# Prompt attention with tokens on the partitions, row maxima and transposing transfers, in a hybrid decoder step on eight cores

### Which function is being tuned?

```python
u = rmsnorm(x, norm_g)
proj = u @ w_in                                   # 1024 -> 8704 columns
lx, lg, sb, scg, sh, sg, q, qg, mg = jnp.split(proj, SPLIT_POINTS, axis=-1)
# branch C: 4 heads of 128, memory keys and values of 256 tokens
s = jnp.einsum('bthd,bmhd->bhtm', qh, mem_k)
p = jax.nn.softmax(s * (1.0 / math.sqrt(XA_HEAD_DIM)), axis=-1)
o = jnp.einsum('bhtm,bmhd->bthd', p, mem_v).reshape(bn, t, XA_WIDTH)
z_c = (o * jax.nn.silu(qg)) @ xa_wo
y = (g_a * z_a + g_b * z_b + g_c * z_c) @ w_out
```

### Which lines change?

In `attend` each block of 512 prompt tokens is handled as four tiles of 128 tokens on the partitions against 256 memory tokens in the columns. The keys are stored with the factor -1/sqrt(128). VectorE takes the minimum of each row of these negated scores, ScalarE does four exponentials of 256 columns, each with its row's bias and an accumulated sum, VectorE takes the reciprocal of the sums and scales the four tiles, and one transposing transfer on SyncE's queue turns the probabilities so that the memory tokens are on the partitions for the product with the values. The products of ones for the sums, the logarithm and exponential on the sums, the spreading transfers and one multiplication by the spread reciprocal go. Ahead of the first tile there are 72 products of ones in place of one (`WARM` was not used before), and 4, 4 and 3 filling products behind the first tiles in place of 5, 5, 3 and 2. There are 10 weight buffers in place of 8, and 2 + 2 probability buffers in place of 4 with 2 for the spread reciprocals. The scheduler is given a table of landing times for the first transfers, and all entries of SHIFT are new (left out here), so the order of the work differs throughout.

```diff
-WARM = 96
-FILL = (5, 5, 3, 2)
+WARM = 72
+ARRIVE = {
+    "sp": (5.0, 5.2, 9.5, 13.8, 16.8, 20.2, 23.1, ...),
+    "pool": (9.1, 13.1, 16.4, 19.5, 22.8, 26.2, ...),
+}
+FILL = (4, 4, 3)
...
-                eng.dma_start(out=out, in_=in_).then_inc(sems[semkey], 16)
+                if turn:
+                    eng.dma_start(out=out, in_=in_, transpose=True).then_inc(sems[semkey], 16)
...
+                if start < 58.0 and landed[q]:
+                    fin = max(fin, landed[q].pop(0))
...
-        NW = 8
+        NW = 10
-        m_rb = [alloc(f"rb{i}", 512, F32) for i in range(2)]
...
-        G.pe([lambda e: e.matmul(warm.ap[:, 0:128], onesb, onesb, start=True, stop=True) for _ in range(1)], 7.0, ...
+        G.pe([lambda e: e.matmul(warm.ap[:, 0:128], onesb, onesb, start=True, stop=True) for _ in range(WARM)], 7.0, ...
...
-            G.dve(lambda e: e.tensor_copy(kT, ps.ap.rearrange("p (k t) -> p k t", k=4)), 1024, ...
+            G.dve(lambda e: e.tensor_scalar(out=kT, in0=ps.ap..., scalar1=-SCALE, scalar2=None, op0=ALU.mult), 1024, ...
...
-                def s1(mc, ps=ps, c0=c0):
-                    return lambda e: e.matmul(ps.ap[:, mc * 512:(mc + 1) * 512], kT[:, hd, mc * 128:(mc + 1) * 128],
-                                              og[:, hd, c0:c0 + 512], start=True, stop=True)
-                G.act(... e.activation(out=pe_.ap, in_=ps.ap, func=AF.Exp, scale=SCALE), 1024, ...
-            G.pe([... e.matmul(psd.ap[32 * tb:32 * tb + 32, 0:512], onesb[:, 0:32], pp(pes[tb])[:, mc, :], ...
-                  for mc in range(2) for tb in range(4)], 0.5, ...
-            G.act(lambda e: e.activation(out=rd, in_=psd.ap, func=AF.Ln), 512, ...
-            G.act(lambda e: e.activation(out=rd, in_=rd, func=AF.Exp, scale=-1.0), 512, ...
-                G.dma("sp", [(... rb_.ap[32 * r:32 * r + 32, :], rd[32 * tb:32 * tb + 32, :]) for r in range(4)], 262144, ...
-                G.dve(... tensor_tensor(out=pe_.ap.bitcast(F32), in0=ps2.ap, in1=sg_.ap[:, c0:c0 + 512], op=ALU.mult), 512, ...
-                G.dve(... tensor_tensor(out=og[:, hd, c0:c0 + 512], in0=pe_.ap.bitcast(F32), in1=rb_.ap, op=ALU.mult), 512, ...
+                G.pe([... e.matmul(ps.ap[:, i * 256:(i + 1) * 256], og[:, hd, c0 + i * 128:c0 + (i + 1) * 128],
+                                   kT[:, hd, :], start=True, stop=True) for i in range(4)], 0.45, ...
+                G.dve(... tensor_reduce(out=as_.ap[:, 0:4], in_=ps.ap.rearrange("p (i m) -> p i m", i=4), op=ALU.min), 1024, ...
+                for i in range(4):
+                    G.act(... activation(out=pe_.ap[:, i * 256:(i + 1) * 256], in_=ps.ap[:, i * 256:(i + 1) * 256], func=AF.Exp,
+                        scale=-1.0, bias=as_.ap[:, i:i + 1], accum_out=as_.ap[:, 4 + i:5 + i]), 256 + 225, ...
+                G.dve(... reciprocal(out=as_.ap[:, 4:8], in_=as_.ap[:, 4:8]), 4, ...
+                for i in range(4):
+                    G.dve(... tensor_scalar(out=pe_.ap[:, i * 256:(i + 1) * 256], in0=..., scalar1=as_.ap[:, 4 + i:5 + i], ...), 256, ...
+                G.dma("sp", [(pt_.ap as "p (k t) -> p k t", pe_.ap as "p (k t) -> p k t", k=8)], 262144, ..., turn=True)
+                G.pe([... e.matmul(ps2.ap as (i t), vb[:, mc, hd * 128:(hd + 1) * 128], pp()[:, mc], ...) for mc in range(2)], 0.45, ...
+                G.dve(... tensor_tensor(out=og[:, hd, c0:c0 + 512], in0=ps2.ap, in1=sg_.ap[:, c0:c0 + 512], op=ALU.mult), 512, ...
```

More of the change, by code:

```diff
@@ L34 @@
 LEAD = 3
-WARM = 96
-FILL = (5, 5, 3, 2)
+WARM = 72
+ARRIVE = {
+    "sp": (5.0, 5.2, 9.5, 13.8, 16.8, 20.2, 23.1, 26.6, 29.8, 33.2, 36.2, 39.3, 42.4, 45.8, 48.8),
+    "pool": (9.1, 13.1, 16.4, 19.5, 22.8, 26.2, 29.4, 33.4, 36.9, 40.1, 43.4, 47.0),
+}
+FILL = (4, 4, 3)
 RS = 1.0 / math.sqrt(1024)
@@ L129, in op, with dma @@
         self._done((key, st.cnt), reads, writes)
-    def dma(self, key, semkey, pairs, reads, writes, stores):
+    def dma(self, key, semkey, pairs, reads, writes, stores, turn=False):
         st = self.streams[key]
@@ L140, in run @@
             for out, in_ in pairs:
-                eng.dma_start(out=out, in_=in_).then_inc(sems[semkey], 16)
+                if turn:
+                    eng.dma_start(out=out, in_=in_, transpose=True).then_inc(sems[semkey], 16)
+                else:
+                    eng.dma_start(out=out, in_=in_).then_inc(sems[semkey], 16)
         st.ops.append(run)
@@ L217 @@
 class Task:
-    __slots__ = ("i", "eng", "dur", "fns", "reads", "writes", "prio", "hs", "tset", "npred", "succ", "pf", "dma", "preds", "start", "gate", "etset", "xgate", "stores", "key")
+    __slots__ = ("i", "eng", "dur", "fns", "reads", "writes", "prio", "hs", "tset", "npred", "succ", "pf", "dma", "preds", "start", "gate", "etset", "xgate", "stores", "key", "turn")
 SHIFT = {
[12 rows of a table removed]
-    "kv.pool": 8.5, "kv.pe": 13, "kv.act": -10.5, "kv.sp": 29, "kv.dve": 89.5, "gates0.pe": 14, "gates0.act": 48, "rec0.act": -20.5,
[59 rows of a table removed]
[9 rows of a table added]
+    "x18.pool": -1, "x18.dve": -1, "x18.pe": -12, "states.sp": 17, "states.dve": 10.5, "states.act": 11.5, "states.pool": 50,
[62 rows of a table added]
 }
@@ L389, in pool, with dma @@
         return self._add("pool", dur, [fn], reads, writes, prio)
-    def dma(self, q, pairs, nbytes, reads, writes, prio, sem, stores=False):
-        t = self._add(q, (0.65 if q == "pool" else 0.45) * len(pairs), None, reads, writes, prio, dma=(pairs, nbytes, sem))
+    def dma(self, q, pairs, nbytes, reads, writes, prio, sem, stores=False, turn=False):
+        t = self._add(q, (0.65 if q == "pool" else 1.3 if turn else 0.45) * len(pairs), None, reads, writes, prio, dma=(pairs, nbytes, sem))
         t.stores = stores
+        t.turn = turn
         return t
@@ L428, in run @@
         dmafree = {"pool": 0.0, "sp": 0.0}
+        landed = {q: list(v) for q, v in ARRIVE.items()}
         curset = None
@@ L528, in run @@
                     sem = h.ring.sem + str(h.phys)
-                S.dma(t.eng, sem, [(o() if callable(o) else o, i() if callable(i) else i) for o, i in pairs], reads, writes, t.stores)
+                S.dma(t.eng, sem, [(o() if callable(o) else o, i() if callable(i) else i) for o, i in pairs], reads, writes, t.stores, t.turn)
             else:
@@ L639, in build_program @@
         m_sgs = alloc("sgs", 4 * TS, BF16)
+        m_as = [alloc(f"as{i}", 8, F32) for i in range(2)]
         ident, identb, onesb, pT, dv, stat = m_ident.ap, m_identb.ap, m_ones.ap, m_pT.ap, m_dv.ap, m_stat.ap
@@ L715, in build_program @@
         warm = Handle(PS, 1)
-        G.pe([lambda e: e.matmul(warm.ap[:, 0:128], onesb, onesb, start=True, stop=True) for _ in range(1)], 7.0, [m_ones.t], [warm.tok], -300)
+        G.pe([lambda e: e.matmul(warm.ap[:, 0:128], onesb, onesb, start=True, stop=True) for _ in range(WARM)], 7.0, [m_ones.t], [warm.tok], -300)
         G.act(lambda e: e.activation(out=stat[:, 120:121], in_=cst[:, 1:2], func=AF.Ln), 1, [m_cst.t], [m_stat.tok("pre")], -300, LN)
@@ L1042, in kv @@
             G.pe([tr(hd, mc) for hd in range(4) for mc in range(2)], 1.5, [m_kvo[0].t, m_ident.t], [ps.tok], P)
-            G.dve(lambda e: e.tensor_copy(kT, ps.ap.rearrange("p (k t) -> p k t", k=4)), 1024, [ps.tok], [m_kT.t], P)
+            G.dve(lambda e: e.tensor_scalar(out=kT, in0=ps.ap.rearrange("p (k t) -> p k t", k=4), scalar1=-SCALE, scalar2=None, op0=ALU.mult),
+                  1024, [ps.tok], [m_kT.t], P)
         qs = m_qs.ap
         m_sg = [side("sg", 8256, TT, BF16)]
-        m_pe = [side(f"pe{i}", 12384 + i * 2048, 1024, BF16) for i in range(4)]
-        m_rd = Mem("rd", PERM, 512, F32)
-        sgring, pering, rbring = ring("sg", m_sg), ring("pe", m_pe), ring("rb", m_rb, True)
+        m_pe = [side(f"pe{i}", 12384 + i * 2048, 1024, BF16) for i in range(2)]
+        m_pt = [side(f"pt{i}", 16480 + i * 2048, 1024, BF16) for i in range(2)]
+        sgring, pering, ptring, asring = ring("sg", m_sg), ring("pe", m_pe), ring("pt", m_pt, True), ring("as", m_as)
         t_og = [[m_og.tok(f"og{hd}_{i}") for i in range(5)] for hd in range(4)]
@@ L1081, in attend @@
             P += 6.79
-            pes = [Handle(pering) for _ in range(4)]
-            rd = m_rd.ap
-            pp = lambda pe_: pe_.ap.rearrange("p (k t) -> p k t", k=2)
-            for tb, pe_ in enumerate(pes):
+            for tb in range(4):
                 c0 = tb * 512
-                P1 = P + tb * 5
+                P1 = P + tb * 8.55
                 G.tag = f"att{hd}{tb}"
-                ps = Handle(PS)
-                def s1(mc, ps=ps, c0=c0):
-                    return lambda e: e.matmul(ps.ap[:, mc * 512:(mc + 1) * 512], kT[:, hd, mc * 128:(mc + 1) * 128],
-                                              og[:, hd, c0:c0 + 512], start=True, stop=True)
-                G.pe([s1(mc) for mc in range(2)], 0.45, [m_kT.t, t_og[hd][tb]], [ps.tok], P1, [pe_])
```

(55 more changed lines are left out.)

### Where does the old version spend its time?

The page is one execution under the profiler, slowest core; times in us unless marked ns, Lnnn a source line. Parts: engine busy times, 40 slices in busy tenths (PEclk is TensorE's granted clock), DMA queues, the critical chain, the costliest instruction groups (busy, mean ns, idle before and its releaser), DMA issues.

```text
span 722.2 us, 13551 instructions; the slowest of 8 cores (719.7 to 722.2 us)
## 1 busy us (share of the span) xinstructions
PE 700.2 (97%) x5097; PEld 462.7 (64%) x5097; DVE 402.2 (56%) x416; ACT 336.9 (47%) x435; POOL 172.8 (24%) x210
## 2 busy tenths in 40 slices
PE   4899999999999999999999999999999999999996
PEld 3887766666666666666666666666666666665443
DVE  3545206566958869886866879732213312134667
ACT  2664426888986795885931121231221121210535
POOL 3432200000000000000000635644516270732000
PEclk9999999999999999999999999999999999999998
DMA  8972493133133322343043677662356392277736
GB/s 190 259 217 31 106 157 90 30 63 56 17 54 59 58 40 52 57 70 49 10 107 55 121 177 178 143 100 37 46 77 105 49 136 45 30 170 235 239 140 241
DMA packets 32416, 73.99 MB, mean 102 GB/s; under 512 B 4464, under 2 KB 8880, under 8 KB 32096
## 3 DMA queue, kind: packets, MB, share of 16 engines
q0 software_dynamic: 18000, 31.60, 30.3%
q1 hardware_dynamic: 14352, 41.52, 17.7%
HBM read 90.73 MB, written 9.88 MB: 139 GB/s over the span
## 4 chain that ended last, share of the span: by engine, by line
PE 93%; DMA 3%; ACT 1%; DVE 1%; issue 1%; SPq 0%; POOL 0%; ACTq 0%; DVEq 0%; POOLq 0%
PE PP L739 75%; PE PP L1348 8%; PE PP L783 6%; PE PP L834 1%; DMA R<-xp 1%; DMA R<-memp 1%; PE PP L1092 1%; PE PP L1026 1%; PE PP L1113 1%; DMA R<-w_in 1%; DVE R L842 1%; ACT R L822 0%; PE PP L1227 0%; PE PP L1100 0%; ACT R L1078 0%
## 5 line engine op out<-in xcount | busy, mean ns | idle before, releaser
L739 PE MATMUL PP<-R 128*128 128x344 bf16 x3768 | 557.3, 309 | 1.6 <-ACT R L947 0.5
L739 PEld LDWEIGHTS PP<-R 128*128 128x128 bf16 x3768 | 366.9, 98 | 187.5 <-issue 6.9
L1285 ACT ACTIVATE R<-PP 128x688 f32<-128x688 f32 x72 | 53.4, 745 | 219.9 <-PE PP L739 197.4
L1294 DVE SCALAR_TENSOR_TENSOR R<-R,PP 128x688 f32<-128x688 f32 x72 | 62.5, 869 | 133.8 <-PE PP L739 130.1
L141 POOL DMA_DIRECT2D R<-w_in x68 | 39.1, 575 | 294.8 <-PE PP L739 196.4
L783 PE MATMUL PP<-R 128*128 128x128 bf16 (+3 forms) x672 | 56.6, 242 | 4.0 <-issue 2.0
L1348 PE MATMUL PP<-R 128*128 128x512 bf16 x256 | 55.4, 379 | 0.0
L783 PEld LDWEIGHTS PP<-R 128*128 128x128 bf16 x672 | 46.6, 100 | 11.1 <-issue 5.2
L1298 POOL TENSOR_TENSOR R<-R 128x688 f32<-128x688 f32 x24 | 40.5, 1687 | 20.8 <-DVE R L1294 20.4
L1303 POOL TENSOR_TENSOR R<-R 128x688 bf16<-128x688 f32 x24 | 42.3, 1772 | 12.8 <-DVE R L1294 11.2
L1348 PEld LDWEIGHTS PP<-R 128*128 128x128 bf16 x256 | 25.0, 98 | 30.1
(11 more groups left out here) (139 smaller groups left out, 517.7 us busy)
## 6 DMA issues: line engine op xcount, KB each, us to landing
R<-w_in POOLq DMA_DIRECT2D x68, 256.0 KB, 4.5
R<-xp SPq DMA_DIRECT2D x32, 512.0 KB, 9.1
R<-ck SPq DMA_DIRECT2D x16, 512.0 KB, 4.8
y_p<-R SPq DMA_DIRECT2D x16, 512.0 KB, 3.3
R<-R SPq DMA_DIRECT2D x64, 64.0 KB, 2.0
R<-cv POOLq DMA_DIRECT2D x16, 256.0 KB, 7.5
R<-w_out POOLq DMA_DIRECT2D x8, 256.0 KB, 7.4
R<-xa_wo POOLq DMA_DIRECT2D x14, 128.0 KB, 3.0
```

What stands on the lines that cost most here:

```text
L739: return lambda e: e.matmul(ps.ap[:, b * 512:b * 512 + BLK], lhs(k), rhs[:, k, c:c + BLK], start=(k == 0), stop=(k == nk - 1))
L1285: G.act(lambda e, ps=pg[u], th_=th_: e.activation(out=b3(th_.ap), in_=pv(ps), func=AF.Tanh, scale=0.5), UW, [pg[u].tok], [th_.tok], Px - E ...
L1294: G.dve(lambda e, zp=zp, th_=th_, dst=dst: e.scalar_tensor_tensor(out=b3(dst.ap), in0=b3(th_.ap), scalar=1.0, in1=pv(zp), op0=ALU.add, op1 ...
```

### What were the times without the change?

| quantity | value |
|---|---|
| median of 3 executions | 723.51 us (722.99 to 723.92) |
| the profiled execution | 723.84 us |
| span of its slowest core (core 5) | 722.2 us |
| spans of all cores | 719.7 to 722.2 us |
| TensorE matmul busy | 700.2 us (97%) |
| TensorE weight loads busy | 462.7 us (64%) |
| VectorE busy | 402.2 us (56%) |
| ScalarE busy | 336.9 us (47%) |
| GpSimd busy | 172.8 us (24%) |
| granted TensorE clock, mean of the cores | 0.996 to 0.999 |

### Did it help?

The edit hardly moved the run time (-0.23%).

The changed kernel takes 722.16 us (median of 12 executions) against 723.77 us for the kernel before (12 executions in turn with it). The ratio is 0.9977, with a 95% interval of 0.9969 to 0.9985: faster by 0.23%, or 1.6 us. In some executions the cores of one die ran slower; the medians here include them (776 and 824 us of the changed kernel's 12), the ratios leave them out, and without them the changed kernel's median is 722.0 us.

The account below looks back on a forecast made before the run. TensorE was taken to bound the kernel, with VectorE and ScalarE close behind during attention. The sum was 723.5 - 2.5 (ones products) - 0.5 (opening) + 0.3 (waits) = 720.8 us, range 714 to 730 us.

Parts of the forecast that it names:

- This term of the sum: In attention on TensorE: the products of ones for the sums go, saving 2.5 us.
- The scores as 64 products of 256 columns: In attention on TensorE: same number of columns as before, 64 products of 256 for 32 of 512, about neutral.
- The opening: Ahead of the first tile: 72 products fill waiting time; early gain mostly waited away, 0.5 us with four fewer filling products.
- The added work of ScalarE and VectorE: In attention over 16 blocks: some 17 us net on ScalarE and 27 us on VectorE, with room between 150 and 400 us.
- The price of the longer chain: In attention: score tiles hold two banks over 3 us instead of 1; 0.3 us of TensorE waits, net of new order.
- strongest way to a slower kernel: Attention chain gets too little time; TensorE waits half a microsecond in each of 16 blocks: 729 us; slower given 0.32.

### Why the prediction came out right, and what it misjudged

The prediction was 720.8 us, faster than before by 2.7 us, and the kernel became faster, from 723.8 to 722.2 us. The main cause is that 32 products with a matrix of ones, which summed the exponentials over the memory tokens, are gone from TensorE, the engine that bounds the kernel. They were busy for 2.5 us before, 2.2 us from start to start. Put back into the changed kernel with the rest of the order untouched, they made it 725.0 us, 2.8 us slower and above the kernel before. This term of the sum, 2.5 us, was right in kind and size.

**The scores as 64 products of 256 columns instead of 32 of 512, called about neutral.** Right: 9.4 us for 9.0 us busy, 7.4 us for 7.0 us from start to start. The product with the values, not in the sum, is 1.1 us busier and takes no more time from start to start.

**The opening: 0.5 us of gain by 72 products of ones ahead of the first tile.** Wrong, by as much as it was. With 72 opening products 722.2 us, with one 722.3 us. The reason given, that tiles and weights set the pace and an early gain is waited away, was right, and should have been carried to its end: nothing. In the trace it is clearer still. After the 72 products TensorE waits 1.5 us for a weight block and 2.5 us for the second tile, and from 12 to 20 us the clock is granted at 0.56 to 0.58 of full, the level that the kernel before had at its first products. In the first 60 us TensorE spent 19.8 us (median over the cores) on something other than useful columns, and 19.2 us before.

**The added work of ScalarE and VectorE, estimated at 17 and 27 us.** VectorE's busy time rose by 27.3 us, as estimated, ScalarE's by 11.7 us. An exponential takes 474 ns and the read of its sum 194 ns, but the two overlap, so that the 64 of them kept ScalarE busy for 36.1 us, 0.56 us each, where 0.6 us was estimated. The rest of the difference is mainly 23 table loads of 1283 ns in place of 25, 2.6 us that the estimate did not have.

**The price of the longer chain, set at 0.3 us net of what the new order wins.** The net came out small, and on the other side: between 100 and 400 us TensorE waits 0.8 us in the changed kernel, and 1.4 us before. The reason given was that a score tile holds its banks for over 3 us instead of 1 us. From the first score product to the end of the last exponential it was 6.3 us instead of 2.1 us (medians of 16 tiles), twice what was assumed, and it still cost nothing in this order. So the net was reached without seeing how large its two parts are, and that it is nearly right is in good part luck. With an emptied table of priorities the new attention costs 20.6 us more than the old one (763.0 against 742.4 us); in the order of before it costs 45 us (768.5 against 723.8 us). The prediction's strongest way to a slower kernel, half a microsecond for each of 16 blocks and 729 us in all, had the right mechanism and far too low a price: in an order fitted to neither, the new attention costs 1.3 us per block, 20.6 us for 16. Not all of that is the chain; the longest wait of TensorE there, 8.7 us, is for a step of the short convolution, behind VectorE work that is mostly not attention. What kept this cost away is the new order, which the prediction mentioned in half a sentence. That the fit succeeded here is measured; that it had to was not foreseeable from the trace of before.

**The end of the kernel was not in the sum.** The new order puts 32 small products of the sample tile ahead of the last output tile, where they stand on the chain for 1.0 us; before, they ran behind it. With the old priorities for the output stage the kernel took 721.3 us, 0.8 us less by the medians and 0.3 us by the ratios to runs of the kernel before on the same chip; in the traces TensorE's time off useful columns from 650 us to the end is 0.7 us less. So about 0.7 us of what the ones products gave was given back there.

The sum as the runs and traces show it: 2.2 to 2.8 us gained by the ones products, nothing by the opening, 0.5 to 0.9 us gained by fewer pauses between 100 and 400 us, about 0.7 us lost at the end, and about 1 us lost in the first 100 us, which no run isolated. That leaves about the 1.6 us measured, against 2.7 us forecast.

### What carries over to other kernels?

Where one engine is full from end to end, an instruction taken from it was worth its own time (2.2 us from start to start, 2.8 us in the run that put it back), and work moved to engines with room was free only because the fixed order of the instructions was fitted to it; the same new attention took 722, 763 or 769 us by its order alone. So when a change lengthens a chain, ask for the price of the chain in an unfitted order and for who re-fits it, before judging by the free time of the other engines. Products that only raise TensorE's clock were worth nothing here, because the work that could have used the clock came behind waits: ask what stands behind them before adding them.

### What did the runs show of the hardware?

The clock won by opening products did not last over the waits behind them. On core 0, eight transposes took 0.61 us at 7.89 us, behind 72 opening products, and 1.01 us at 13.30 us, behind waits of 1.51 and 2.47 us; 24 products of 128 columns then took 2.72 us. At either level the last product's own time is in such a figure, so the distance between starts is read from differences: 24 products took 2.72 us and 8 took 1.01 us, or 107 ns for each further one; at the faster level, in the kernel before from 21 us on, 24 took 1.50 us and 8 took 0.61 us, or 56 ns. These are the two levels of 1.2 and 2.4 GHz. The Trainium skill, page "TensorE: Matmul & The Clock Gate", section "Wait — 56ns, not 53.3ns?", gives 106.7 and 55.6 ns from start to start for back-to-back products of 128 columns. The trace agrees on both levels.

The granted clock in the rows is not to be trusted for the first products of these kernels. With one opening product the stretch from 9 to 12 us reads 1.00, although eight products there take 1.01 us, as long as those that the changed kernel runs where its rows read 0.56:

```profile
9.00:12.00 3.00, 1.95 (x19) 1.58 (x16) 1.36 (x2) 0.80 (x1) 0.00 (x0) 1.00 1.02 219
```

An exponential with an accumulated sum is two instructions on ScalarE: 474 ns for 256 columns and 194 ns to read the sum, which overlap by about 0.1 us. Four such pairs took 2.54 us, against 1.03 us for one exponential of 1024 columns without a sum. Sixteen transposing transfers of 128 rows by 1024 values of two bytes took a median of 4.9 us from issue to landing in the changed kernel, and 3.4 us in the run with the new attention in the old order, beside the plain reads of 512 KB of sample keys at 5.4 and 4.6 us; TensorE waited for them not at all in the one and 1.2 us in the other.
